# The depthwise convolution of a Conformer module as a discrete Fourier transform on TensorE, with its layer norm on token-major rows

**Trace summary.** One profiled execution on the slowest core, in us unless ns is written; L12 is line 12 of the kernel. 1 busy time (PEld: TensorE's weight loads), 2 busy tenths in 40 slices (PEclk: granted clock), 3 DMA queues, 4 the chain that ended last, 5 costly groups with the idle time before them and its releaser, 6 DMA issues. The chain is left out here.

```text
span 3685.1 us, 52799 instructions
## 1 busy us (share of the span) xinstructions
PE 3419.0 (93%) x20112; PEld 3242.2 (88%) x20112; DVE 1630.1 (44%) x2607; ACT 859.2 (23%) x1486; POOL 909.3 (25%) x680
## 2 busy tenths in 40 slices
PE   4899788999999998689999999999997999999998
PEld 3888577999999997678888988989886999999997
DVE  4399934222222225445546464464647222222234
ACT  2111042211111112233233333323332111111112
POOL 2222122221221212232333323223232212112120
PEclk8999889999999999799999999999998999999999
DMA  3010001111111111111121111111110111111111
GB/s 93 24 34 23 12 21 30 41 40 46 46 40 46 45 40 29 33 30 43 43 58 31 41 43 40 51 32 53 37 36 25 41 46 44 41 46 40 46 46 55
DMA packets 226619, 148.07 MB, mean 40 GB/s; under 512 B 7480, under 2 KB 208536, under 8 KB 226422
## 3 DMA queue, kind: packets, MB, share of 16 engines
q1 hardware_dynamic: 226289, 145.53, 13.4%
q10 hardware_dynamic: 173, 0.39, 0.0%
HBM read 131.18 MB, written 15.44 MB: 40 GB/s over the span
## 5 line engine op out<-in xcount | busy, mean ns | idle before, releaser
L494 PE MATMUL bank<-xhi,whi 128*128 128x368 f32 x3840 | 1290.9, 336 | 97.1 <-POOL xlo L1623 36.6
L494 PE MATMUL bank<-xhi,wlo 128*128 128x368 f32 x3840 | 1277.2, 333 | 5.8 <-issue 5.8
L494 PE MATMUL bank<-xlo,whi 128*128 128x368 f32 x3840 | 1280.8, 334 | 0.0
L1614 POOL TENSOR_TENSOR wlo<-stage,whi 128x1024 fp32r<-128x1024 f32 x220 | 538.7, 2449 | 1732.2 <-ACT whi L927 1732.2
L494 PEld LDWEIGHTS bank<-xhi,whi 128*128 128x128 f32 x3840 | 731.6, 191 | 124.0 <-issue 72.3
L494 PEld LDWEIGHTS bank<-xlo,whi 128*128 128x128 f32 x3840 | 731.0, 190 | 2.9
L494 PEld LDWEIGHTS bank<-xhi,wlo 128*128 128x128 f32 x3840 | 731.3, 190 | 0.0
L1360 DVE TENSOR_TENSOR h<-h,bank 128x368 f32<-128x368 f32 x528 | 284.3, 538 | 717.9 <-PE bank L494 717.9
L494 PE MATMUL bank<-ahi,whi 128*128 128x368 f32 x1440 | 492.8, 342 | 4.3 <-DVE alo L1341 3.8
L494 PE MATMUL bank<-alo,whi 128*128 128x368 f32 x1440 | 476.2, 331 | 0.0
L494 PE MATMUL bank<-ahi,wlo 128*128 128x368 f32 x1440 | 476.1, 331 | 0.0
(11 more groups left out here) (193 smaller groups left out, 3089.9 us busy)
## 6 DMA issues: line engine op xcount, KB each, us to landing
stage<-in_ssd_w_in SPq DMA_DIRECT2D x48, 512.0 KB, 4.1
stage<-in_ffn_w_gate SPq DMA_DIRECT2D x44, 512.0 KB, 3.8
stage<-in_ffn_w_up SPq DMA_DIRECT2D x44, 512.0 KB, 3.8
stage<-in_ffn_w_down SPq DMA_DIRECT2D x44, 512.0 KB, 3.5
stage<-in_cf_w_pw SPq DMA_DIRECT2D x24, 512.0 KB, 4.0
arena<-in_state_ssm SPq DMA_DIRECT2D x16, 512.0 KB, 4.8
out_ss_s<-arena SPq DMA_DIRECT2D x16, 512.0 KB, 3.2
stage<-in_ssd_w_out SPq DMA_DIRECT2D x16, 512.0 KB, 3.5
```

The lines of the kernel that those rows point to most:

```text
L494: mm = pe.matmul(bank[b][:, 0:TC], w[:, slot, w0:w0 + P], x[:, k, cs], start=n == 0, stop=n == 3 * len(offs) - 1)
L1614: pool.tensor_tensor(wlo[:, slot, :], stage[:, slot, :], whi[:, slot, :].bitcast(F32), ALU.subtract)\
```

**Starting point.**

| | us |
|---|---|
| median of 3 runs | 3696.08 |
| lowest and highest run | 3681.42, 3702.7 |
| span of the profiled execution | 3685.1 |
| median of the runs less this span | 10.98 |
| PE busy in the span | 3419.0 (93%) |
| DVE busy in the span | 1630.1 (44%) |

**Reference program.**

```python
def causal_dwconv(x_hist, w, b):
    c = x_hist.shape[-1]
    y = lax.conv_general_dilated(x_hist, w[:, None, :].astype(x_hist.dtype), window_strides=(1,), padding='VALID',
                                 dimension_numbers=('NWC', 'WIO', 'NWC'), feature_group_count=c)
...
```

**Patch.** The 31 taps become a circular convolution of length NF = 127 over stretches ("windows") of tokens. A window holds 30 rows of history and NW = 97 new tokens, so the prompt has 11 windows and the samples have 3 (three sequences in one window, their 24 new rows first and 90 cached rows behind them): WIN = 14 windows.

- **Turning g.** `glu` holds one tile's g with the prompt's windows overlapping in it. PE transposes all 14 windows of each tile into banks 6 and 7 (`turn_gates`, four sets of 4, 4, 3 and 3), and ACT copies them to `gt`, [window row, window, 1024 channels] (`keep_gates`). This stands where `taps` and `tap_sums` stood.
- **Spectra of the taps.** `spectra()`: four float32 matmuls of 512 columns turn the 31 x 1024 taps into `wspec`; a constant table of cosines and sines comes by DMA.
- **Per window,** behind the last tile: `analyse` (2 float32 matmuls, 512 columns), `products` (4 DVE products of a PSUM bank with `wspec`), `synthesize` (4 float32 matmuls, 512 columns; the bias rides in a row of ones), `keep_sums` (2 ACT copies), `stats` (DVE, 2 bn_stats of 512 and a bn_aggr), `normalise` (one DVE tensor_scalar of 1024), `turn_back` (8 PE transposes), `silus` (8 ACT SiLUs of 97 columns from PSUM and one copy of 776 to `xhi`), and one POOL subtraction of 776 to `xlo`. The roots are taken in three groups (ACT) with their reciprocals (DVE).
- **Order.** `BEHIND` puts the turning back of windows 0 to 8 behind windows 7 to 13; window 9 follows the first chunk's pair of W2, and windows 10 to 13 the second chunk's.
- **Gone:** `history()`, the diagonals, `tails`, the DVE taps, the whole channel-major layer norm. Three parameter DMAs at the start give way to three others behind the first weights. The stores of the caches move from ACT's queue to SP's.

```diff
-            def taps(m, a, nt=CT):
...
+            def turn_gates(m, a):
+
                 pe.wait_ge(g_glu, NC * m + NC)
                 G = glu[a]
...
+                    wait(pe, gt_kept, 4 * m + n - 1)
+                    b = bank[6 + n % 2]
+                    for w in range(w0, w1):
...
+            def analyse(x):
...
+                    wait(pe, t_ready, 2 * (x - 2) + half + 1)
+                    pe.matmul(bank[2 * (x % 2) + half][:, :], tab_k[:, kd:kd + P], gt[:, w, half * 512:half * 512 + 512],
+                              start=True, stop=True).then_inc(x_done, 1)
...
+                    pe.wait_ge(t_ready, 2 * x + half + 1)
+                    wait(pe, c_kept, 2 * (x - 1) + half + 1)
+                    pe.matmul(bank[4 + half][0:n, :], tab_k[:, k1:k1 + n], gt[:, w, hs], start=True, stop=False)
+                    pe.matmul(bank[4 + half][0:n, :], tab_k[:, k2:k2 + n], prod[:, x % 2, hs], start=False, stop=True)\
+                        .then_inc(c_done, 1)
...
+            analyse(0)
+            analyse(1)
+            for x in range(WIN):
+                synthesize(x)
+                if x + 2 < WIN:
+                    analyse(x + 2)
+                for y in BEHIND.get(x, ()):
+                    turn_back(y)
...
+            pw2_first(0)
+            turn_back(9)
+            pe.wait_ge(c_kept, 2 * WIN)
+            pw2_first(1)
+            for x in range(10, WIN):
+                turn_back(x)
+            pw2_first(2)
...
+            for x in range(WIN):
+                keep_sums(x)
+                if x == 6:
+                    roots(0)
+                elif x == 9:
+                    roots(1)
+                for y in BEHIND.get(x, ()):
+                    silus(y)
+            roots(2)
+            for x in range(9, WIN):
+                silus(x)
...
+            products(0)
+            for x in range(WIN):
+                if x + 1 < WIN:
+                    products(x + 1)
+                if x in (7, 11):
+                    inverses(x // 8)
+                for y in BEHIND.get(x, ()):
+                    normalise(y)
+                stats(x)
...
+            pool.wait_ge(w_lo, 6)
+            pool.memset(gt[96:P, 0:PW, :], 1.0).then_inc(gt_blank, 1)
```

More of the change, by code:

```diff
@@ L17 @@
 from contextlib import ExitStack
+import numpy as np
 import concourse.bass as bass
@@ new lines, in synthesize @@
+            def synthesize(x):
+                w, n, col, kd, k1, k2 = window(x)
+                for half in range(2):
+                    hs = slice(half * 512, half * 512 + 512)
+                    pe.wait_ge(t_ready, 2 * x + half + 1)
[3 more added lines that the diff above has]
+                        .then_inc(c_done, 1)
@@ L582, in _, with turn_back @@
+            def turn_back(x):
+                w, n, col, kd, k1, k2 = window(x)
+                pe.wait_ge(cn_ready, x + 1)
+                for q in range(2):
+                    wait(pe, y_silu, 2 * (x - 1) + q + 1)
+                    for k in range(4):
+                        mm = turn(bank[6 + q][:, k * NW:k * NW + n], gt[0:n, w, (4 * q + k) * P:(4 * q + k + 1) * P], n)
+                    mm.then_inc(tb_done, 1)
             pe.wait_ge(x_kept[0], 9)
@@ new lines, in keep_sums, with roots @@
+            def keep_sums(x):
+                w, n, col, kd, k1, k2 = window(x)
+                for half in range(2):
+                    act.wait_ge(c_done, 2 * x + half + 1)
+                    act.activation(gt[0:n, w, half * 512:half * 512 + 512], bank[4 + half][0:n, :], ACT.Copy).then_inc(c_kept, 1)
+            def roots(r):
+                a, b = LN_GROUPS[r]
+                act.wait_ge(ln_aggr, b)
+                act.activation(rstd[:, a:b], mv[:, a:b, 1], ACT.Sqrt, bias=eps[:, 0:1]).then_inc(ln_root, 1)
@@ new lines, in silus @@
+            def silus(x):
+                w, n, col, kd, k1, k2 = window(x)
+                wait(act, l_lo, x - 1)
+                for q in range(2):
+                    act.wait_ge(tb_done, 2 * x + q + 1)
+                    for k in range(4 * q, 4 * q + 4):
+                        a = act.activation(ybuf[:, x % 2, k, 0:n], bank[6 + q][:, (k % 4) * NW:(k % 4) * NW + n], ACT.Silu,
+                                           bias=params[:, C_LNB + k:C_LNB + k + 1], scale=params[:, C_LNG + k:C_LNG + k + 1])
+                    a.then_inc(y_silu, 1)
+                act.wait_ge(y_silu, 2 * x + 2)
+                act.activation(xhi[:, :, col:col + n], ybuf[:, x % 2, :, 0:n], ACT.Copy).then_inc(l_hi, 1)
@@ new lines, in stats, with inverses @@
+            def stats(x):
+                w, n, col, kd, k1, k2 = window(x)
+                wait(dve, ln_aggr, x - 1)
+                for half in range(2):
+                    dve.wait_ge(c_kept, 2 * x + half + 1)
+                    dve.bn_stats(bst[0:n, x % 2, 6 * half:6 * half + 6], gt[0:n, w, half * 512:half * 512 + 512]).then_inc(c_stat, 1)
+                dve.wait_ge(c_stat, 2 * x + 2)
+                dve.bn_aggr(mv[0:n, x, :], bst[0:n, x % 2, :]).then_inc(ln_aggr, 1)
+            def inverses(r):
+                a, b = LN_GROUPS[r]
+                dve.wait_ge(ln_root, r + 1)
+                dve.reciprocal(rstd[:, a:b], rstd[:, a:b]).then_inc(ln_inv, 1)
@@ L1308, in res @@
+            normalise(9)
+            inverses(2)
+            for x in range(10, WIN):
+                normalise(x)
             def res(m, a):
```

407 lines of the change are left out of this document (198 added, 209 removed).

**After the run.** Run time went down by 2.5%.

| | us |
|---|---|
| after, median of 4 runs (lowest to highest) | 3603.06 (3594.2 to 3604.93) |
| before, median of 4 runs (lowest to highest) | 3697.18 (3681.42 to 3702.7) |
| ratio after to before, 95% interval | 0.9754 (0.9736 to 0.9773) |
| span of the profiled execution after, and its run time | 3602.3, 3604.03 |

A forecast was written before the change was run, and what follows sets the result against it. PE and DVE were both full in the tile loop. Loop saves 131 us, waiting 21, means and squares 33, `xlo` 11; windows cost 86, idle 25; 84 less gives span 3601, plus 11.0 makes 3612 us, range 3595 to 3630.

The forecast's parts named there:

- The likeliest case: Whole kernel: PE sets the pace of the windows, 3612 us, own range 3595 to 3630; chance 0.75.
- last two turns: End of tile loop: PE transposes of g, 3.0 us, then 2.5 us for the last, which finds ACT free.
- loop over the windows: Behind the tile loop: PE's 80.8 us for 14 windows and nine turnings back, plus 5 us for weak spots.
- tail: Behind the window loop: three chunks' W2 products, idle between them, and four windows' SiLUs and splits, 51.6 us in all.
- pair ends: End of the third chunk's pair of W2, behind which both kernels are the same: 447.3 us against 534.1 before.
- saved at the pair: At the W2 pair's end: 86.8 us less, rounded down to 84 as joints between engines counted next to nothing.
- its idle is too short for the slow clock: Around `spectra`, ahead of `pw1(1)`: PE's short idle brings no slow clock, so `pw1(1)` takes 24.2 us.
- The rival that the clock falls in every turn: Tile loop: PE idles about 1.4 us in each 3.0 us turn and only transposes otherwise, lowering its clock; chance 0.05.
- the lower of its two bounds: Windows, DVE: one bn_stats of 512 columns takes 0.66 us from below, 3.4 from above; lower end taken.
- the rival of a second engine: Windows: DVE (slow bn_stats, port stall) or ACT sets the pace; DVE 116 us against 86, time 3642; chance 0.16.
- weak spots: Window 9 (ACT waits and changes tables, about 9 us against PE's 6) and windows 11 and 12 (two turnings back each).
- the 5 us of stalls: Window loop: 5 us added to PE's 80.8 us for windows 9, 11 and 12, giving 86.

**Why the prediction was right.**

Forecast were 3612 us (3588 to 3646) and faster; measured 3603.06. The likeliest case came about, PE-bound windows. By its steps:

| step | forecast | measured |
|---|---|---|
| `pw1(1)` starts | 116.8 | 114.8 |
| `pw1(1)` ends, first turn | 141.0 | 141.2 |
| turn 6 begins (tile period) | 304.2 (27.2) | 306.2 (27.5 in the mean) |
| last two turns | 5.5 | 6.7 |
| windows start | 309.7 | 312.9 |
| loop over the windows | 86 | 89.4 |
| tail | 51.6 | 51.5 |
| pair ends | 447.3 | 453.8 |
| saved at the pair | 86.8, taken as 84 | 80.3 |

*Start.* Two errors cancel. The spectra took 5.65 us (109.14 to 114.79) where 5.2 had been taken, but the first pair ended at 109.1 instead of 111.6, as all began 1.1 us earlier and its last chunk ran at the lower clock for 2.6 us instead of 6.0 (matmuls 0.31 us apart from 99.61 to 102.23, before from 100.70 to 106.69). So `pw1(1)` began 2 us earlier than forecast. But the sentence that its idle is too short for the slow clock was wrong: the row from 114.8 to 118.8 has the clock at 0.50, though PE was idle for only 0.76 of the 5.8 us before. 24.2 us became 26.4.

*Turns.* The mechanism was right, to the wait for ACT's first copy (1.3 us) and the second (0.4). Taken were 3.0, measured 3.1 to 3.3 (periods of 27.3 and 27.5 less 24.2), and the last two, back to back, took 1.2 us more than forecast. About half of that is their wait for each other's copies and half the clock: in the run with unused matmuls, whose clock stayed at 1.00 here, the same two turns took 6.1 us instead of 6.7. The rival that the clock falls in every turn did not come about: it was 1.00 in each of the seven turns that stand behind a `pw1`. It fell in the eighth, which follows another turn: to 0.61 from 310 to 313 us, behind some 4 us of transposes and waits alone (306.2 to 310). (1.00 in an idle of 2.5 us) and the earlier trace rows (transposes alone, at 0.50 and then 0.88) had stood against the rival, and the trace of after agrees with them in seven turns of eight. What the rival would have cost in each `pw1` no run shows; `pw1(1)` alone began at the lower clock, and took the 2.2 us more that stand above.

*Windows.* Float32 matmuls of 512 columns are 0.86 us apart as taken from 368 columns, so 5.15 a window against 5.2. Two records for each, as the sum takes them, are there in both kernels: 432 of L573 for 216 matmuls before, 56 for the 28 of `analyse` after. bn_stats, for which nothing stood in the trace before, is at the lower of its two bounds (0.69 us), and the DVE part of the rival of a second engine fell with it. That was a good guess more than a reading: the earlier trace rows gives DVE's passes no common price for a column, as 1040 columns took 0.82 us and 512 took 0.69. Groups of DVE's instructions from 350 to 404 us of the kernel after (count, busy, mean ns, idle before), with `normalise` for 97 rows:

```profile
L1417 DVE BATCH_NORM_STATS2 bst<-arena 97x6 f32<-97x512 f32 x12 | 7.9, 685 | 10.2 <-ACT arena L1128 10.2
...
L1431 DVE TENSOR_SCALAR arena<-arena,mv,rstd 97x1024 f32<-97x1024 f32 x7 | 5.5, 792 | 0.0
```

What the loop lost lies where the prediction had put its weak spots, windows 11 and 12: 4.1 us of waits, and the lower clock behind them, 6.6 - 3.4 = 3.1 us in one synthesis and 4.8 - 3.4 = 1.4 in the next. The mis-sized term is the 5 us of stalls: they were meant for waits alone, and the waits came to about that, but the clock added 4.5. On the other side a turning back took 0.67 us instead of 0.92, some 2 us less for nine, and small terms make up the rest (the windows of the samples take up to 5.45 us instead of 5.15, and the first analyses ran in part at the lower clock). With the same code, the run with unused matmuls took 86.5 us from its first analysis (310.74) to the loop's last turning back, against 88.6 here, so 2 of the 3.4 us are no more than what differs from one execution to the next. The doubled statistics and the wide SiLUs tell the two engines apart: DVE had room, ACT had none, although what the wide SiLUs gave is in part the missing gain and bias. The one place where DVE is late is `normalise` at 380.92, in DVE's and POOL's timelines:

```profile
380.92 3.02 DVE L1431 TENSOR_SCALAR arena<-arena,mv,rstd 24x1024 f32<-24x1024 f32 x2
```

```profile
380.98 1.70 POOL L1793 TENSOR_TENSOR xlo<-arena,xhi 128x776 fp32r<-128x776 f32 x1 [2.75 <-ACT xhi L1147]
```

Two passes of 0.79 take 3.02 us while POOL makes `xlo`: 1.4 us longer, the stall of the earlier trace rows once more, and PE's wait of 0.79 us at 383.27 comes from it. The prediction's sum for the rival of a second engine has it as a port stall, 1.9 us in every window; no run shows that ports are its cause, and in the loop of the kernel after it came once, with these 1.4 us. bn_stats did not show it: two at 377.04, under another `xlo`, kept their 1.29 us. Nor did passes that read PSUM: a product at 386.45 took 0.68 us under the `xlo` of 386.48, and in the kernel before L1261 took 0.28 us all eight times, one of them (240.54) beside 1.91 us of POOL. In the run with doubled statistics it went the other way round once: there POOL's `xlo` of 192 columns at 390.30, begun during a `normalise`, took 1.80 us instead of 0.56.

*Tail.* 51.5 against 51.6, again with two small errors. SiLUs are 0.34 apart, not 0.30, and ACT loads its table only once the wait for PE is over (410.81, 1.28 us, behind 3.46 us of idle), so the first gap was 6.5 us, not 5.4. The last chunk was shorter by a microsecond.

*From the sum to the median.* This step was wrong, though it moved the forecast less than its range. 11 us were added for the difference between the median and the profiled span, as if they lay outside the span. But the profiled execution of the kernel after took 3604.03 us by the run's time with a span of 3602.3: 1.7 us lie outside. The rest is that the profiled execution of before was one of its quicker ones. By the span the forecast was 3601 against 3602.3; the 9 us by which 3612 is high are this step. That the spans agree to 1.3 us is luck in part: the pair saved 3.7 us less than the 84, and the part behind it happened to be 2.5 us shorter. By the medians 94.1 us were saved, 14 more than at the pair. The part behind the pair scatters by more than that (see the end), and no run shows whether the change has a share in it.

**What to carry to other kernels.**

When two engines are both full in a loop, relieving either alone gains only what lies behind the loop (here 20 or 30 us), and relieving both gains far more than the sum (80): a change that moves the work from both to a third form is to be judged on both busy times. The order of small hand-overs between engines (transposes that wait for ACT's copies, roots and SiLUs that PE waits for) was worth another 31 us at the pair's end here, more than a third of what the transform itself gave, and 20 us by the medians. Compare kernels at the last point behind which they are alike, not by their spans, and look in the timeline whether a difference arose behind the edit: code that was the same reached the same place up to 4 us apart, and one experiment here owed most of its gain to that. The part behind scattered by up to 30 us.

**What the runs showed of the hardware that was not expected.**

The common code behind the pair does not take the same time in each execution. Span less the pair's end was 3151.0 us before, 3148.5 and 3145.1 in two executions of the kernel after, 3135.0 with wide SiLUs and 3164.9 with the unused matmuls, though nothing is changed there. Most of it lies in the stage of the state-space mixer, 25.7 of the 29.9 us between the last two. The same stretch of it, by the windows view of the kernel before, after, with wide SiLUs and with unused matmuls (the clock is the number behind POOL's):

```profile
1507.70:2817.50 1309.80, 1213.83 (x7698) 1131.69 (x7699) 700.18 (x1238) 406.68 (x897) 397.84 (x451) 0.97 0.14 40
```

```profile
1427.90:2730.10 1302.20, 1215.58 (x7699) 1134.68 (x7700) 698.49 (x1239) 406.51 (x897) 398.24 (x451) 0.97 0.14 40
```

```profile
1411.10:2704.10 1293.00, 1207.19 (x7698) 1126.36 (x7699) 698.45 (x1238) 406.18 (x897) 397.85 (x451) 0.98 0.14 40
```

```profile
1420.70:2739.40 1318.70, 1230.93 (x7698) 1148.48 (x7699) 698.07 (x1238) 407.20 (x897) 397.84 (x451) 0.96 0.14 40
```

The same instructions and the same work on DVE, ACT and POOL, but 1293 us at a granted clock of 0.98 and 1319 at 0.96. The clock goes with the time at the two ends; the two rows in the middle differ by 7.6 us at the same rounded clock, so it isn't shown that it is all of it, and no run here shows what decides it from one execution to the next.

The same holds on a small scale in the loop. Five executions had nearly the same three waits ahead of the synthesis of window 12 (0.8, 1.15 and 0.56 us). That synthesis took 6.6 us in both executions of the kernel after (granted 0.54 and 0.55), 5.3 with unused matmuls (which come later) and with the turns spread (0.68 in both), and 5.0 with doubled statistics (0.71), against 3.4 at the full clock. At the start of `pw1(1)` the same: it began at the lower clock in the kernel after (0.50 from 114.8 us), while in the second execution of it PE's first matmuls there ran at the higher one and the clock fell only later (0.17 us apart from 115.94 to 116.27, 0.31 from 116.53 to 119.59).
